# Hybrid attention block on eight cores: causal scores by 64-token chunks, and a sum of squares in two fp32r parts

### What is the reference?

```python
def rmsnorm(x, g):
    y = xf * lax.rsqrt(jnp.mean(xf * xf, axis=-1, keepdims=True) + EPS)   # sum of squares over 1024 features
    return y * g

# GLA, in chunks of 64 tokens, 4 heads, dk = 128, dv = 256
scores = jnp.einsum('bnthk,bnshk->bnhts', q_dec, k_dec)      # within one chunk only
scores = jnp.where(causal, scores, 0.0)
o_intra = jnp.einsum('bnhts,bnshv->bnthv', scores, vf)
o = o_intra + jnp.einsum('bnthk,bnhkv->bnthv', q_dec, states)
```

### What was edited?

First, the sum of squares goes through ones in fp32r as two parts: ScalarE copies `ones` into `ones_r` and the sum into `sum_half[:, 0]`, VectorE writes the rest into `sum_half[:, 1]`, and TensorE does four fp32r matmuls in place of two fp32 ones, one of the eight groups later (`SQUARES_BEFORE = 4`). Second, steps `SC` and `OG` work on the two diagonal 64 x 64 quarters of a head's scores alone.

```diff
-SQUARES_BEFORE = 3
+SQUARES_BEFORE = 4
...
             high(3)
+            act.wait_ge(x_add, KB - 1)
+            a.activation(ones_r[:], ones[:], ACT.Copy).then_inc(sum_hi, 1)
+            a.activation(sum_half[:, 0], x_sqs[:, 0], ACT.Copy).then_inc(sum_hi, 1)
             act.wait_ge(x_lo, KB)
             a.activation(xo[1][:], xg[1][:, :, 0:P].bitcast(F32), ACT.Copy).then_inc(xo_done, 1)
...
                 v.tensor_tensor(w_a2[r, :], wa2_raw[r, :], w_a2[r, :].bitcast(F32), ALU.subtract).then_inc(wa2_lo, 1)
+            dve.wait_ge(sum_hi, 2)
+            v.tensor_tensor(sum_half[:, 1], x_sqs[:, 0], sum_half[:, 0].bitcast(F32), ALU.subtract).then_inc(sum_lo, 1)
             low(2)
             low(3)
...
-                    for h in range(GLA_HEADS):
-                        v.copy_predicated(masked[:, h], causal, blocks(7)[:, h]).then_inc(masked_done, 1)
+                    for c in range(2):
+                        r = slice(c * CHUNK, (c + 1) * CHUNK)
+                        v.copy_predicated(masked[r, :, r],
+                                          causal[r, r].unsqueeze(1).to_broadcast([CHUNK, GLA_HEADS, CHUNK]),
+                                          blocks(7)[r, :, r]).then_inc(masked_done, 1)
...
-                pe.wait_ge(x_add, KB - 1)
+                pe.wait_ge(sum_hi, 2)
                 for g in range(2):
-                    ins = t_.matmul(ps[:, 4 + g, :], ones[:], x_sqs[:, 0, g * HALF:(g + 1) * HALF], start=True, stop=True)
+                    t_.matmul(ps[:, 4 + g, :], ones_r[:], sum_half[:, 0, g * HALF:(g + 1) * HALF], start=True, stop=False)
+                pe.wait_ge(sum_lo, 1)
+                for g in range(2):
+                    ins = t_.matmul(ps[:, 4 + g, :], ones_r[:], sum_half[:, 1, g * HALF:(g + 1) * HALF],
+                                    start=False, stop=True)
                 ins.then_inc(rs_pe, 1)
...
                     for h in range(GLA_HEADS):
-                        ins = t_.matmul(blocks(7)[:, h], k_dec[:, h], q_dec[:, h], start=True, stop=True)
+                        for c in range(2):
+                            r = slice(c * CHUNK, (c + 1) * CHUNK)
+                            ins = t_.matmul(blocks(7)[r, h, r], k_dec[:, h, r], q_dec[:, h, r], start=True, stop=True)
...
-                        t_.matmul(o, masked[:, h], v_tok[:, h], start=True, stop=False, skip_group_check=True)
                         for c in range(2):
                             r = slice(c * CHUNK, (c + 1) * CHUNK)
+                            t_.matmul(o[r], masked[r, h, r], v_tok[r, h], start=True, stop=False,
+                                      skip_group_check=True)
                             ins = t_.matmul(o[r], q_dec[:, h, r], state[:, c, h], start=False, stop=True,
                                             skip_group_check=True)
```

More of the change, by code:

```diff
@@ L308, in program @@
         with ExitStack() as region:
+            sb("hold_ac6", [P, a_floats + c_floats + 2 * KB * WA_ROWS * RANK + KB * RANK + SEQ], F32, region)
+            sum_half = sb("sum_half", [P, 2, SEQ], F32R, region)
+            ones_r = sb("ones_r", [P, P], F32R, region)
+        with ExitStack() as region:
             sb("hold_ac2", [P, a_floats + c_floats], F32, region)
@@ L350, in program @@
         x_hi, x_sq = sem("x_hi"), sem("x_sq")
-        x_lo, x_add = sem("x_lo"), sem("x_add")
+        x_lo, x_add, sum_hi, sum_lo = sem("x_lo"), sem("x_add"), sem("sum_hi"), sem("sum_lo")
         alow_pe, rs_pe, rs_ln, rs_exp = sem("alow_pe"), sem("rs_pe"), sem("rs_ln"), sem("rs_exp")
@@ L1248, in _ @@
                         pe.wait_ge(swat_lo, 2)
-                        pe.wait_ge(masked_done, GLA_HEADS)
+                        pe.wait_ge(masked_done, 2)
                     elif i == 1:
```

### What does the profiler show before the change?

The page is one execution under the profiler, slowest core; times in us unless marked ns, Lnnn a source line. Parts: engine busy times, 40 slices in busy tenths (PEclk is TensorE's granted clock), DMA queues, the critical chain, the costliest instruction groups (busy, mean ns, idle before and its releaser), DMA issues.

```text
span 347.2 us, 4412 instructions; the slowest of 8 cores (345.5 to 347.2 us)
## 1 busy us (share of the span) xinstructions
PE 339.0 (98%) x1612; PEld 271.2 (78%) x1612; DVE 278.7 (80%) x336; ACT 247.1 (71%) x335; POOL 1.0 (0%) x7
## 2 busy tenths in 40 slices
PE   7899999999999999999999999999999999999996
PEld 6567788888788888888887578687878888888884
DVE  2599699877986575557589975989999989998893
ACT  4796769757974464533959688877889888888870
POOL 0000000000000000000000000000000000000000
PEclk9999999999999999999999999999999999999999
DMA  8999443350998745659629999999999999999601
GB/s 183 296 268 279 134 121 125 121 171 4 265 328 249 258 178 164 185 185 297 203 86 270 338 318 337 329 334 340 319 328 327 318 338 325 328 330 333 215 2 60
DMA packets 23781, 83.21 MB, mean 240 GB/s; under 512 B 2768, under 2 KB 3152, under 8 KB 23760
## 3 DMA queue, kind: packets, MB, share of 16 engines
q1 hardware_dynamic: 22896, 81.47, 73.8%
q10 hardware_dynamic: 864, 1.46, 1.4%
HBM read 82.40 MB, written 0.52 MB: 239 GB/s over the span
## 4 chain that ended last, share of the span: by engine, by line
PE 85%; DVE 8%; DMA 3%; ACT 1%; SPq 1%; issue 1%; DVEq 0%
PE ps L1031 26%; PE ps L1033 25%; PE ps L1032 25%; DVE w_lo L748 5%; DMA w_raw<-xt 3%; PE ps L1310 1%; PE ps L1300 1%; PE ps L1333 1%; PE ps L1177 1%; ACT xg_hi L534 1%; PE ps L1281 1%; PE ps L1278 1%; PE ps L1134 1%; PE ps L1061 1%; PE ps L1269 1%
## 5 line engine op out<-in xcount | busy, mean ns | idle before, releaser
L748 DVE TENSOR_TENSOR w_lo<-w_raw,w_hi 128x1024 fp32r<-128x1024 f32 (+1 forms) x63 | 73.7, 1208 | 7.0 <-ACT w_hi L510 7.0
L510 ACT ACTIVATE w_hi<-w_raw 128x1024 fp32r<-128x1024 f32 (+1 forms) x63 | 64.8, 1045 | 16.9 <-PE ps L1033 16.8
L748 DVE TENSOR_TENSOR w_lo<-w_more,w_hi 128x1024 fp32r<-128x1024 f32 x41 | 48.6, 1221 | 0.1
L510 ACT ACTIVATE w_hi<-w_more 128x1024 fp32r<-128x1024 f32 x41 | 43.3, 1063 | 7.6 <-PE ps L1033 7.5
L748 DVE TENSOR_TENSOR w_lo<-w_gt,w_hi 128x1024 fp32r<-128x1024 f32 x32 | 37.9, 1221 | 2.9 <-ACT w_hi L510 2.9
L1031 PE MATMUL ps<-w_hi,xo_hi 128*128 128x512 f32 x96 | 38.8, 404 | 0.0
L510 ACT ACTIVATE w_hi<-w_gt 128x1024 fp32r<-128x1024 f32 x32 | 33.6, 1063 | 5.9 <-PE ps L1033 5.7
L1032 PE MATMUL ps<-w_lo,xo_hi 128*128 128x512 f32 x96 | 37.6, 392 | 0.0
L1033 PE MATMUL ps<-w_hi,xo_lo 128*128 128x512 f32 x96 | 37.6, 391 | 0.0
L1031 PE MATMUL ps<-w_hi,act_h_hi 128*128 128x512 f32 x64 | 26.0, 405 | 0.4 <-DVE act_h_lo L1001 0.4
L1031 PE MATMUL ps<-w_hi,act_u_hi 128*128 128x512 f32 x64 | 25.3, 395 | 0.0
(11 more groups left out here) (224 smaller groups left out, 688.9 us busy)
## 6 DMA issues: line engine op xcount, KB each, us to landing
w_raw<-wt SPq DMA_DIRECT2D x57, 512.0 KB, 7.2
w_more<-wt SPq DMA_DIRECT2D x41, 512.0 KB, 17.2
w_gt<-wt SPq DMA_DIRECT2D x32, 512.0 KB, 14.8
w_gates<-wt SPq DMA_DIRECT2D x9, 512.0 KB, 4.7
w_raw<-xt SPq DMA_DIRECT2D x8, 512.0 KB, 8.3
w_raw<-xh SPq DMA_DIRECT2D x6, 448.0 KB, 6.7
w_gates<-xh SPq DMA_DIRECT2D x2, 448.0 KB, 8.3
w_raw<-wt SPq DMA_DIRECT2D x2, 256.0 KB, 6.4
```

The source lines that it names most:

```text
L510: a.activation(w_hi[:, m % SLOTS, 0:size], raw_piece(n, size), ACT.Copy).then_inc(hi_done, 1)
L748: v.tensor_tensor(w_lo[:, s, 0:size], raw_piece(w_at(m), size), w_hi[:, s, 0:size].bitcast(F32), ALU.subtract).then_inc(lo_done, 1)
```

### How long did it take before?

| | us |
|---|---|
| median of 3 runs | 349.53 (348.73, 349.53, 391.8) |
| the profiled execution | 349.02 |
| its span on core 7, the slowest | 347.2 |
| spans of the 8 cores | 345.5 to 347.2 |
| PE, DVE, ACT busy | 339.0, 278.7, 247.1 |

### Faster or slower?

The kernel now needs 1.0% more time.

The changed kernel took 353.06 us (median of 6 runs) against 349.43 us for the one before, measured again beside it. The ratio is 1.0103, with a 95% interval of 1.0088 to 1.0119: slower by 3.6 us, beyond the noise and within 2%. The profiled execution took 352.19 us, and its spans are 349.6 to 350.4 us on the eight cores.

The account below looks back on a forecast made before the run. TensorE, busy 98% of the span, was taken to bound the kernel. 349.02 - 0.6 (squares) - 0.1 (SC) + 4.6 (OG) = 352.9, moved to 353.0 us; own range 351.9 to 354.5, with rival 1 348.0 to 354.8.

Parts of the forecast that it names:

- The bound: TensorE, busy 98% of the span; its shifts before the chain leaves for VectorE at 232.8 us pass on one for one.
- OG: Step with the masked scores' and state's matmuls: sixteen stays of 0.58 us, 9.4 against 4.7, so +4.6 (+3.8 to +5.4).
- The 0.15 of a stay: On PE, each stay in another stationary-block shape costs 0.15 us: 0.10 to empty the array, the rest first weights.
- Rival 1: In OG, only overlapping blocks wait, each column half has its own queue: OG 4.7 as before, time 348.3; chance 0.15.
- rival 2: In OG, no emptying between 64x64 and 128x64: OG 3.5 to 3.7, -1.1, time 347.2; chance 0.08.
- rival 4: In OG, rows and columns change together, a stay costs 0.3 instead of 0.15: OG +7.0, time 355.3; chance 0.07.
- The squares: Sum-of-squares matmuls on PE: four fp32r take 0.93 instead of 1.72 us, 0.2 lost to a wait; -0.6 (-0.2 to -0.8).
- the copy of the root's column: DVE copies it only behind `k_evict`, at 43.1 us, so about 0.2 of PE's 0.78 becomes a wait.
- Rival 3: ACT's copies or DVE's queue add 0.8 us, squares cost +0.2 instead of -0.6, time 353.8; chance 0.08 inside the forecast.
- SC: Scores step on PE: sixteen 64-column matmuls, two at a time, 0.75 against 0.89 us; -0.1 (-0.3 to +0.3).
- The step that was counted as free on DVE: DVE's two larger predicated copies in the scores' masking lie far ahead of whoever uses `masked` and cost nothing.
- The sum: Whole kernel: 349.02 - 0.6 - 0.1 + 4.6 = 352.9, moved to 353.0 us; own range 351.9 to 354.5.

Follow-up runs that it names:

- squares-early run: Kernel before with only the change's edits to the squares, but `SQUARES_BEFORE` back from 4 to 3: squares stage 10.29 us against 10.12, ratio 0.9990 to the kernel before.
- one-shape run: Changed kernel in its own order, each chunk's masked block read with all 128 rows, zero outside the chunk: OG 4.31 us, ratio 0.9949 to the kernel before.

### Why was the prediction right?

**The bound.** That PE's starts decide and a shift ahead of 233 us is passed on one for one held in all twelve kernels: the stretch behind OG is 146.9 to 147.0 us whether OG was 1.05 shorter or 4.54 longer. DVE did get idle time in the longer OG, 4.00 us in one piece in the changed kernel, and it shows nowhere behind OG:

```profile
202.08 1.23 DVE L755 TENSOR_TENSOR w_lo<-w_raw,w_hi 128x1024 fp32r<-128x1024 f32 x1 [4.00 <-ACT w_hi L514]
```

**OG, +4.6 forecast, +4.54 measured.** The 0.15 of a stay, read from two steps of the kernel before, held in the new pair of shapes: 0.57 a stay against 0.58. An estimate from the same 0.43 for two instructions splits the loss. The scores in series instead of in one whole block cost 8 x 0.43 - 4 x 0.43 = 1.7, the state in series another 1.7, and the rest of 4.54, about 1.1, is emptying and exposed weights. So most of the loss is not the emptying itself but that it keeps the two halves of the array from running together. Rival 1 (the halves wait only for themselves) and rival 2 (no emptying) are ruled out by the sixteen steps of two instructions, and rival 4 by their length. Rival 4 feared that rows and columns change together; from one stay to the next the block keeps 64 columns and changes from 64 rows to 128 or back, and that cost the same 0.15 as the change of columns alone in the earlier trace rows.

The trace also divides the 0.15. One stay of the changed kernel and the start of the next, instruction by instruction:

```profile
190.05 0.43 PE L1298 MATMUL ps<-v_tok,masked 64*64 64x256 f32 x1
190.31 0.38 PE L1298 MATMUL ps<-v_tok,masked 64*64 64x256 f32 x1
190.62 0.43 PE L1300 MATMUL ps<-state,q_dec 128*64 128x256 f32 x1
```

The second instruction comes 0.26 behind the first, 0.05 more than the 0.215 of a stream: I put that down to the first weights, which were not loaded ahead. The next stay comes 0.31 behind the second, 0.09 more: the emptying.

**The squares, -0.6 forecast, -0.70 measured.** The mechanism was right, one term was too large: of PE's 0.78 the copy of the root's column was to take back 0.2, and it took 0.08. The forecast let DVE copy the column only once `k_evict` had ended by the row, and the copy starts 0.09 before that (42.13 against 40.99 + 1.23), as successive instructions overlap there. And it held that the dense step of before had waited for the copy. It had not. Between the columns and the step stand two matmuls of L1134, which the forecast left out, and the step follows the second of them at a dense distance. The kernel before:

```profile
43.88 0.40 PE L1134 MATMUL ps<-a_low,w_a 128*128 128x512 f32 x1
44.11 0.40 PE L1031 MATMUL ps<-w_hi,xo_hi 128*128 128x512 f32 x1
44.35 0.40 PE L1032 MATMUL ps<-w_lo,xo_hi 128*128 128x512 f32 x1
```

The changed kernel, with the load of the step's first weights (PEld):

```profile
42.21 0.40 PE L1150 MATMUL ps<-a_low,w_a 128*128 128x512 f32 x1
42.45 0.47 PE L1043 MATMUL ps<-w_hi,xo_hi 128*128 128x512 f32 x1
...
42.42 0.19 PEld L1043 LDWEIGHTS ps<-w_hi,xo_hi 128*128 128x128 f32 x1 [0.25 <-issue]
```

Here too the step starts a dense distance behind, so the full 0.78 earlier in its stage. But its weights are loaded only from 42.42, shortly after VectorE's second copy ended (42.20 + 0.15), and the second dense matmul comes 0.31 behind the first and not 0.24. That the later place of the squares hides the low half, which the forecast only assumed safe by 0.2 us, is shown by the squares-early run. Rival 3 did not come about.

**SC, -0.1 forecast, -0.13 measured.** Sixteen instructions two at a time in 0.62, and 0.76 with the changes of shape around them, where the forecast had 0.75. The step that was counted as free on DVE was free, but the quartered masking saves nothing there: the two copies of 64 x 256 take 0.92 together, the four of 128 x 128 took 0.89.

```profile
123.84 0.92 DVE L932 COPY_PREDICATED masked<-const,ps 64x256 f32<-64x256 int32 x2
```

**The sum, 353.0 forecast, 353.06 measured.** The sum is right by its terms, but that the two agree to 0.1 us is luck. The stages moved by 3.7 and not by the 3.9 of the forecast, and the kernel before, which the forecast took at 349.1, came out at 349.43 when it was measured again. The low end of the forecast's own range does not add up: 349.02 - 0.8 - 0.3 + 3.8 is 351.7 and not 351.9, and nothing hangs on it.

What stays open is what a change between other shapes costs, since the runs vary only these: 128 x 128, 128 x 64 and 64 x 64.

### What carries over to other kernels?

Cutting away the zero part of a matmul's rows saves no time when the moving columns stay, and it costs when it gives the stationary block a shape that its neighbours do not have. Before taking a smaller block, list the shapes in the order in which PE meets them and count the changes. If two halves of the array are to work side by side, no matmul of another shape may stand between theirs, and one shape for all can be worth the price of multiplying zeros: here it took the step from 9.84 to 4.31 us.

### What did the runs show of the hardware?

- Matmuls of one shape on different output halves run together in whatever order the program has them: in the one-shape run, the four instructions of chunk 0 (scores, state) do not hold up those of chunk 1 behind them, 32 instructions in 3.65 us where in series they would take 32 x 0.215 = 6.9.
- The start flag of a matmul reaches beyond its own columns. With the flag on each whole block the output was wrong; with it on the first block of each bank alone, and nothing else changed, it was right, with OG at 4.26 us in both. The Trainium skill has a rule for it (PSUM — Partial Sum Buffer, The four PSUM rules): a first matmul clears the written-bits of the whole bank in the partitions it writes, and a later matmul that finds its bit clear overwrites. The runs agree; that it is the scores' part of the other head in the bank that is lost follows from the rule and is not shown by a run.
